# The first row's choice of experts in two parts, and a norm's factors moved among the rows

### What does this kernel compute?

```python
def peer_ffn(h, w_q, sub_keys, u, v):            # T = 256 tokens, 8 heads, K = 16, NK = 128 keys
    q = (xt @ w_q).reshape(T, PEER_HEADS, 2, PEER_HALF)
    sc = jnp.einsum('thcd,hckd->thck', q, sub_keys)
    s1, i1 = lax.top_k(sc[:, :, 0], K)
    s2, i2 = lax.top_k(sc[:, :, 1], K)
    cand = (s1[..., :, None] + s2[..., None, :]).reshape(T, PEER_HEADS, K * K)
    cand_idx = (i1[..., :, None] * NK + i2[..., None, :]).reshape(T, PEER_HEADS, K * K)
    top_s, top_pos = lax.top_k(cand, K)
    idx = jnp.take_along_axis(cand_idx, top_pos, axis=-1)
    gate = jax.nn.softmax(top_s, axis=-1)
    hid = gelu(einsum('tkd,td->tk', u[idx], xt))
    return einsum('tk,tkd->td', gate * hid, v[idx])
```

### What was edited?

For the first row of each layer, the best 8 of each half of the keys give 8 by 8 sums, from which the best eight experts are taken; a semaphore of its own, `expert_early`, lets GpSimd issue their gathers. Then the weight unit is split, and the other eight experts are taken from the 16 by 16 sums. For both, the sums are laid out as two blocks of 16 by 8, so that places decode alike, with a second table of marks (`iota_pos`). The norm's factors are applied to tile 0 here, and to tile 1 at a slot of row 6 (slots are counted over the layer's gathers). GpSimd's loop over pairs of rows has its first pair written out.

```diff
+EARLY_ROWS = 8
+        iota_pos = inv_freq
@@ gathers (GpSimd)
-                with pool.Fori(0, ROWS // 2) as i:
+                def two_rows(pair, i):
                     for par in range(2):
-                        pool.wait_ge(expert_ready, i * 2 + (layer * (ROWS + 1) + par + 1))
+                        if pair == 0 and par == 0:
+                            pool.wait_ge(expert_early, layer + 1)
+                        else:
+                            pool.wait_ge(expert_ready, i * 2 + (layer * (ROWS + 1) + 2 * pair + par + 1))
                         for k in range(TOPK):
+                            if (pair, par, k) == (0, 0, EARLY_ROWS):
+                                pool.wait_ge(expert_ready, layer * (ROWS + 1) + 1)
                             slot = k % SLOTS
...
+                two_rows(0, 0)
+                with pool.Fori(0, ROWS // 2 - 1) as i:
+                    two_rows(1, i)
@@ VectorE
-            def row_gain(n):
+            def row_gain(n, t):
                 wait_gain(dve, n)
-                for t in range(NT):
-                    ins = V.tensor_tensor(xn[:, t, :], xn[:, t, :], gain[:, ROW_OF[n] % 2, :], ALU.mult)
-                link(ins)
+                link(V.tensor_tensor(xn[:, t, :], xn[:, t, :], gain[:, ROW_OF[n] % 2, :], ALU.mult))
...
+                def sums(of, n):
+                    half = n // EARLY_ROWS
+                    shape = [P, half, n, EARLY_ROWS]
+                    return V.tensor_tensor(of[:, 0:n * n].rearrange("p (c a b) -> p c a b", c=half, a=n),
+                                           top_v[:, 0, 0:n].unsqueeze(1).unsqueeze(3).to_broadcast(shape),
+                                           top_v[:, 1, 0:n].rearrange("p (c b) -> p c b", c=half).unsqueeze(2).to_broadcast(shape), ALU.add)
+
+                def places(at):
+                    V.tensor_scalar(sel_ab[:, 0, at], sel_p[:, at], 3, TOPK - 1, ALU.logical_shift_right, ALU.bitwise_and)
+                    return V.tensor_scalar(sel_ab[:, 1, at], sel_p[:, at], KEYS + EARLY_ROWS - 1, None, ALU.bitwise_and)
+
+                def first_pick():
+                    flat = [cand[:, i].rearrange("p a b -> p (a b)") for i in range(2)]
+                    whole, early, late = slice(0, TOPK), slice(0, EARLY_ROWS), slice(EARLY_ROWS, TOPK)
+
+                    def experts(at, n):
+                        count = at.stop - at.start
+                        shape = [P, count, n]
+                        link(V.tensor_copy(sel_f[:, :, at], sel_ab[:, :, at]))
+                        for c, marks in enumerate((iota, iota_pos)):
+                            ins = V.tensor_tensor(hot[:, c, at, 0:n], ... marks ..., ALU.is_equal)
+                        link(ins)
+                        for c in range(2):
+                            ins = V.tensor_tensor(hot[:, c, at, 0:n], hot[:, c, at, 0:n], ... top_f ..., ALU.mult)
+                        link(ins)
+                        link(V.tensor_reduce(sel_i[:, :, at], hot[:, :, at, 0:n], AX_X, ALU.add))
+                        return V.scalar_tensor_tensor(expert[0][:, at], sel_i[:, 0, at], float(KEYS), sel_i[:, 1, at], ALU.mult, ALU.add)
+
+                    link(V.tensor_copy(st[:, 0], score[:, 0, :].rearrange("p (c k) -> p c k", c=2)))
+                    for c in range(2):
+                        ins = V.max(top_v[:, c, early], st[:, 0, c])
+                    link(ins)
+                    sums(flat[0], EARLY_ROWS)
+                    for c in range(2):
+                        ins = V.max_index(top_i[:, c, early], top_v[:, c, early], st[:, 0, c])
+                    link(ins)
+                    link(V.max(sel_s[:, early], flat[0][:, 0:EARLY_ROWS * EARLY_ROWS]))
+                    V.tensor_copy(top_f[:, :, early], top_i[:, :, early])
+                    link(V.max_index(sel_p[:, early], sel_s[:, early], flat[0][:, 0:EARLY_ROWS * EARLY_ROWS]))
+                    link(places(early))
+                    experts(early, EARLY_ROWS).then_inc(expert_early, 1)
+
+                    split(first_unit + 4)
...
...
+                    V.tensor_scalar(neg_top[:, :], sel_s[:, 0:1], -1.0, None, ALU.mult).then_inc(sel_ready, 1)
+                    link(V.max_index(sel_p[:, late], sel_s[:, late], flat[1]))
+                    link(places(late))
+                    experts(late, TOPK).then_inc(expert_ready, 1)
...
-                for n in pick(0, 0):
-                    picked(0, n)
-                split(first_unit + 4)
-                row_gain((N_PEER0, N_PEER1)[layer])
+                if layer == 0:
+                    V.tensor_copy(iota_pos[:, 0:EARLY_ROWS], iota[:, 0:EARLY_ROWS])
+                    link(V.tensor_scalar(iota_pos[:, EARLY_ROWS:], iota[:, EARLY_ROWS:], float(KEYS - EARLY_ROWS), None, ALU.add))
+                first_pick()
+                row_gain((N_PEER0, N_PEER1)[layer], 0)
                 weigh(0, 0)
...
+                    if slot == PROJ_AT + PROJ_SLOTS + 4:
+                        row_gain((N_PEER0, N_PEER1)[layer], 1)
```

More of the change, by code:

```diff
@@ L501, in build @@
         exp_ready = sem("exp_ready")
+        expert_early = sem("expert_early")
         expert_ready = sem("expert_ready")
@@ L567, in gathers @@
                 done = layer * ROWS * TOPK
-                with pool.Fori(0, ROWS // 2) as i:
+                def two_rows(pair, i):
                     for par in range(2):
-                        pool.wait_ge(expert_ready, i * 2 + (layer * (ROWS + 1) + par + 1))
+                        if pair == 0 and par == 0:
+                            pool.wait_ge(expert_early, layer + 1)
+                        else:
+                            pool.wait_ge(expert_ready, i * 2 + (layer * (ROWS + 1) + 2 * pair + par + 1))
                         for k in range(TOPK):
+                            if (pair, par, k) == (0, 0, EARLY_ROWS):
+                                pool.wait_ge(expert_ready, layer * (ROWS + 1) + 1)
                             slot = k % SLOTS
-                            pool.wait_ge(slot_free, i * (2 * TOPK) + (done + SLOTS * layer + par * TOPK + k + 1))
+                            pool.wait_ge(slot_free, i * (2 * TOPK) + (done + SLOTS * layer + (2 * pair + par) * TOPK + k + 1))
                             pool.sem_inc(gather_turn, 1)
@@ L1464, in peer, with order @@
                 CHOICE = 28
+                def order(row, n):
+                    return row * CHOICE + (layer * (ROWS * CHOICE + 2) - (CHOICE - 2) + n)
+                def sums(of, n):
[4 more added lines that the diff above has]
+                                           top_v[:, 1, 0:n].rearrange("p (c b) -> p c b", c=half).unsqueeze(2).to_broadcast(shape), ALU.add)
@@ new lines, in places @@
+                def places(at):
[9 more added lines that the diff above has]
+                        for c, marks in enumerate((iota, iota_pos)):
+                            ins = V.tensor_tensor(hot[:, c, at, 0:n], sel_f[:, c, at].unsqueeze(2).to_broadcast(shape),
+                                                  marks[:, 0:n].unsqueeze(1).to_broadcast(shape), ALU.is_equal)
+                        link(ins)
+                        for c in range(2):
+                            ins = V.tensor_tensor(hot[:, c, at, 0:n], hot[:, c, at, 0:n],
+                                                  top_f[:, c, 0:n].unsqueeze(1).to_broadcast(shape), ALU.mult)
+                        link(ins)
[15 more added lines that the diff above has]
+                    split(first_unit + 4)
+                    for c in range(2):
+                        ins = V.match_replace(st[:, 1, c], top_v[:, c, early], st[:, 0, c], LOWEST)
+                    link(ins)
+                    for c in range(2):
+                        ins = V.max(top_v[:, c, late], st[:, 1, c])
+                    link(ins)
+                    sums(flat[0], TOPK)
+                    for c in range(2):
+                        ins = V.max_index(top_i[:, c, late], top_v[:, c, late], st[:, 1, c])
+                    link(ins)
+                    V.tensor_copy(top_f[:, :, late], top_i[:, :, late])
+                    link(V.match_replace(flat[1], sel_s[:, early], flat[0], LOWEST))
+                    link(V.max(sel_s[:, late], flat[1]))
+                    V.tensor_scalar(neg_top[:, :], sel_s[:, 0:1], -1.0, None, ALU.mult).then_inc(sel_ready, 1)
+                    link(V.max_index(sel_p[:, late], sel_s[:, late], flat[1]))
+                    link(places(late))
+                    experts(late, TOPK).then_inc(expert_ready, 1)
@@ L1488, in pick @@
                     yield 9
-                    step(V.tensor_tensor(cand[:, 0], top_v[:, 0].unsqueeze(2).to_broadcast([P, TOPK, TOPK]),
-                                         top_v[:, 1].unsqueeze(1).to_broadcast([P, TOPK, TOPK]), ALU.add))
+                    step(sums(flat[0], TOPK))
                     for c in range(2):
@@ L1506, in pick @@
                     yield 18
```

(12 more changed lines are left out.)

### Where does the old version spend its time?

How to read it: one execution, slowest core, us unless ns; L and a number is a source line. 1 busy time by engine, 2 the same in 40 slices (tenths; PEclk the granted TensorE clock), 3 DMA queues, 4 the chain that set the end, 5 groups by cost and what they waited for, 6 DMA issues and landing times.

```text
span 2459.3 us, 28039 instructions
## 1 busy us (share of the span) xinstructions
PE 2135.1 (87%) x9222; PEld 1397.5 (57%) x9222; DVE 1721.0 (70%) x3650; ACT 782.9 (32%) x1437; POOL 606.1 (25%) x520
## 2 busy tenths in 40 slices
PE   7999899999999889887777878999798987777877
PEld 7999789989777544432222227977554532222324
DVE  5455665558555778888787876646778887878785
ACT  4334653346664222221111115344322211111114
POOL 0000000000100445544434430000244544443440
PEclk9999999999999899999999999999899999999999
DMA  6554335544324899999999994543799999999994
GB/s 249 184 186 171 120 105 187 188 162 172 120 69 148 351 420 414 408 421 418 416 409 409 417 418 181 188 154 142 281 419 413 409 419 420 415 408 417 405 421 165
DMA packets 101192, 726.65 MB, mean 295 GB/s; under 512 B 11616, under 2 KB 11744, under 8 KB 13280
## 3 DMA queue, kind: packets, MB, share of 16 engines
q0 software_dynamic: 74016, 539.00, 53.3%
q1 hardware_dynamic: 25200, 181.41, 20.6%
q10 hardware_dynamic: 1872, 4.88, 0.6%
HBM read 724.21 MB, written 1.05 MB: 295 GB/s over the span
## 4 chain that ended last, share of the span: by engine, by line
PE 45%; DVE 18%; DMA 18%; issue 14%; ACT 4%; POOL 2%; DVEq 0%; POOLq 0%; ACTq 0%
PE bank L1641 44%; DMA arena<-in_uv,expert 17%; DVE arena L1542 3%; DVE arena L1585 2%; POOL arena L578 2%; DVE lw_rounded L1060 1%; ACT w_hi L628 1%; DVE arena L1519 1%; DVE arena L1515 1%; DVE top_i L1493 1%; DVE sel_i L1521 1%; DVE arena L1484 1%; DVE top_i L1482 1%; ACT xn L666 1%; DVE top_v L1487 1%
## 5 line engine op out<-in xcount | busy, mean ns | idle before, releaser
L1641 PE MATMUL bank<-arena 128*128 128x512 f32 (+2 forms) x2472 | 1076.8, 571 | 243.8 <-DVE arena L1542 240.7
L1641 PEld LDWEIGHTS bank<-arena 128*128 128x128 f32 (+1 forms) x2472 | 429.4, 195 | 816.3 <-DVE arena L1542 506.9
L578 POOL DMA_INDIRECT arena<-in_uv,expert x512 | 595.3, 1163 | 1181.1 <-PE bank L1641 628.4
L1585 DVE SCALAR_TENSOR_TENSOR arena<-arena,xn 128x1024 f32<-128x1024 f32 x512 | 627.1, 1225 | 237.4 <-DMA arena<-in_uv,expert 223.8
L1060 DVE TENSOR_TENSOR lw_rounded<-lw,w_hi 128x2048 fp32r<-128x2048 f32 x169 | 389.2, 2306 | 229.7 <-ACT w_hi L628 226.6
L1641 PE MATMUL bank<-xT_hi,w_hi 128*128 128x256 f32 x1352 | 419.6, 310 | 16.8 <-DVE lw_rounded L1060 8.8
L984 ACT ACTIVATE act_h<-hid 128x1 f32<-128x1 f32 x512 | 103.8, 203 | 1022.3 <-DVE arena L1585 1021.9
L628 ACT ACTIVATE w_hi<-lw 128x2048 fp32r<-128x2048 f32 x169 | 322.9, 1916 | 280.7 <-PE bank L1641 249.8
L1641 PE MATMUL bank<-xT_hi,lw_rounded 128*128 128x256 f32 x1352 | 384.8, 285 | 0.0
L1641 PE MATMUL bank<-xT_lo,w_hi 128*128 128x256 f32 x1352 | 384.7, 285 | 0.0
L1641 PEld LDWEIGHTS bank<-xT_hi,w_hi 128*128 128x128 f32 x1352 | 261.0, 193 | 38.8 <-issue 26.5
(11 more groups left out here) (201 smaller groups left out, 1495.9 us busy)
## 6 DMA issues: line engine op xcount, KB each, us to landing
lw<-in_units SPq DMA_DIRECT2D x171, 1024.0 KB, 4.8
arena<-in_uv,expert POOLq DMA_INDIRECT x512, 11.8
wide<-in_wide POOLq DMA_DIRECT2D x2, 1024.0 KB, 10.5
gain<-in_gains ACTq DMA_DIRECT2D x4, 512.0 KB, 6.6
h<-in_x SPq DMA_DIRECT2D x2, 512.0 KB, 6.3
arena<-in_ret_consts ACTq DMA_DIRECT2D x1, 1024.0 KB, 6.1
out<-xn SPq DMA_DIRECT2D x2, 512.0 KB, 2.6
consts<-in_consts ACTq DMA_DIRECT2D x1, 592.5 KB, 5.9
```

Of the source, the lines that this page charges most:

```text
L578: nc.gpsimd.indirect_dma_start(out=rows_uv[:, slot, :], out_offset=None, in_=table, in_offset=bass.IndirectOffsetOnAxis(ap=expert[par][:, ...
L1585: V.scalar_tensor_tensor(rows_uv[:, slot, 0:D], rows_uv[:, slot, 0:D], 1.0, xn[:, tile, :], ALU.mult, ALU.mult, accum_out=hid[par][:, k:k ...
L1641: return nc.tensor.matmul(o, lhsT, rhs, start=start, stop=stop, **more)
```

### How long did it take before?

| | us |
|---|---|
| median of three runs | 2457.98 (2455.86 to 2458.98) |
| profiled execution | 2461.43 |
| its span | 2459.3 |
| TensorE busy in it | 2135.1 |
| VectorE busy | 1721.0 |
| GpSimd busy | 606.1 |
| queue of the gathers | 539.00 MB, 53.3% of 16 DMA engines' span |

### What was predicted before the run?

The prediction took DMA to set the pace once a layer's gathers run (419 GB/s, share 1.01). Earlier starts of 5.1 + 4.9 us less 2 x 1.6 us gave 6.8 us: 2450.8 us predicted, range 2446.5 to 2454.5.

### Did it help?

| | before | after |
|---|---|---|
| median, us (12 runs each, same chip) | 2458.52 | 2451.02 |
| lowest to highest | 2454.75 to 2462.78 | 2447.25 to 2454.17 |
| span of the profiled execution | 2459.3 | 2451.8 |
| TensorE busy in it | 2135.1 | 2135.8 |
| VectorE busy | 1721.0 | 1724.3 |

A forecast was written before the change was run, and what follows sets the result against it.

The forecast's parts named there:

- 10.0 us of earlier gather starts: At each layer's start: the first gather issues about 5.1 us earlier in layer 1 and 4.9 in layer 0.
- 3.2 us taken off for a weight unit's load: At the gathers' start: first data meets the second half of a weight unit's load, so 1.6 us a layer is deducted.
- Its own sum of 6.8 us: Whole kernel: net gain over both layers, 5.1 + 4.9 - 2 x 1.6 = 6.8 us.
- The early choice takes 3.8 us instead of 8.9.: First row's choice on VectorE: 3.8 us instead of 8.9 us until GpSimd may issue the first gather.
- What starts the stream earlier ends the kernel earlier.: Each layer's gathers: DMA sets the pace at 419 GB/s, so an earlier start carries to the end if unbroken.
- The split moves forward: Ahead of the rows: third early head and first GELU start sooner; slot 0 frees about as much earlier as gathers begin.
- The strongest way to the other side: Slots come free no sooner, the queue runs dry after eight gathers, both layers lose the gain: 2458.5 us; within 0.2% had 0.19.
- Tile 1's factors are off the path.: Tile 1's norm factors, half of 2.35 us on VectorE, fall where VectorE has idle time.
- 1.6 us a layer are lost to the weight unit's load.: At the gathers' start: a weight unit loading at 352 GB/s meets the first gathers' data; 1.6 us a layer is lost.

### Why was the prediction right, and which terms were mis-sized?

The forecast was 2450.8 us, from 10.0 us of earlier gather starts less 3.2 us taken off for a weight unit's load. (Its own sum of 6.8 us, taken from the 2457.98 us of before, gives 2451.2.) The measured time was 2451.02 us (7.5 us less than the 2458.52 us of before on the same chip, with 5.4 to 9.1 us inside the 95% interval). **The main cause: the stream of gathers, which keeps all DMA engines full at 419 GB/s to the layer's end, is issued 5.0 us earlier in each layer and is 4.4 and 4.0 us ahead 16 us after the choice begins; and slot 0, the first of the eight buffers, comes back 6.5 and 5.5 us earlier, so the stream doesn't break.** The stretch from the first choice's first operation to the last dot product fell by as much, from 671.03 to 666.72 us in layer 0 and from 671.24 to 667.07 us in layer 1.

- *The early choice takes 3.8 us instead of 8.9.* Right: the early eight experts are written 3.9 us after the copy that begins the choice. The first gather goes out 5.03 and 5.04 us earlier, where 4.9 and 5.1 were said.
- *What starts the stream earlier ends the kernel earlier.* Right. With GpSimd made to wait for all sixteen experts, all else as in the changed kernel, the gathers were issued 8.1 us later and the stretches became 5.3 and 5.5 us longer (ratio to before 1.0007). With the split put ahead of the early part's last operations the gathers were issued 2.2 us later and the stretches were 2.0 and 1.1 us longer, which is no clear excess over the 1.2 and 1.6 us by which stretches differed without a known cause.
- *The split moves forward and brings the third early head (the last of the three whose scores TensorE computes ahead of the rows), the first GELU and slot 0 with it.* Right, and the gain needs it: with the split put behind both parts of the choice, the early gathers went out just as early, but the ninth came 24.8 us after the first instead of 17.0, the engines fell to 127 and 66 GB/s in the two windows of 2 us behind the eighth gather's data, and the ratio was 0.9996. Without the early split the early issue brings nothing, then. What the early split brings alone isn't shown: no kernel with it kept the start of before. The forecast said that slot 0 comes back about as much earlier as the gathers begin; it came back 0.4 to 1.4 us more. The forecast hadn't seen that the third head would also run faster, 8.4 us from the start of the split that it waits for to ScalarE's first move of its products instead of 10.5 in layer 0, since TensorE no longer stands idle for 4.4 us ahead of it and keeps its full clock.
- *The strongest way to the other side: the queue runs dry after eight gathers, since VectorE finishes the late part before its first dot product.* The outcome is what the kernel with the late split shows, but by another wait. There the first dot product was done at 813.5 us, and the first GELU waited until 822.9 us for the third head's move and the load of its table. In the changed kernel too ScalarE was free for the first GELU only at 818.95 us, 1.3 us after the first dot product.
- *Tile 1's factors are off the path.* Right as to the gain: put back, they left the stretches within 0.5 us and the time no longer (ratio 0.9956); moved alone they brought nothing (1.0009). Whether they cost a few tenths isn't settled.
- *1.6 us a layer are lost to the weight unit's load.* The mechanism was right, the net size wrong: 5.03 less 4.31 and 5.04 less 4.17 are 0.7 and 0.9 us. The load was all but through 9.05 and 9.24 us after the copy, and the gathers' first bytes came only then, 3.8 and 3.6 us earlier than before for an issue that was 5.0 us earlier. So 1.2 and 1.5 us were lost there, close to the forecast. What it left out is that part of this comes back: before, the gathers started slowly, at 147 and then 229 GB/s in two windows of 1 us, and 0.57 MB in their first 2 us; after, two gathers were issued and the third had begun to be when the load ended (layer 0), and they moved 0.81 MB (layer 0) and 0.79 MB (layer 1) in their first 2 us, which is 0.6 and 0.5 us of the steady rate. The Trainium skill ("DMA: Bandwidth & Descriptors", Issuing engines are not separate DMA queues) says that transfers started by different engines run on the same 16 DMA engines and interleave. The trace agrees for the next unit's load, which moved 0.75 MB between 818 and 822 us beside 0.96 MB of gathers; for the first unit it shows no sharing, since between 810 and 811 us its load alone moved the 434 GB/s, with the first gather issued at 807.78 us and no byte of it moved before 811.8 us.
- *What the forecast left out.* It took nothing off outside the two layers' stretches; the profiles show 1.0 us more there, 0.58 us of it behind the last dot product, where a chain of 96 TensorE products took 24.22 us at a mean granted clock of 0.91 instead of 23.66 us at 0.93. Nothing shows this to be the change's doing: with the early choice and tile 1's factors put back they took 23.70 us, with the split ahead of the early part's end 23.66 us, and in the kernel with the factors alone moved, without the early choice, 24.77 us. Between the layers it was 267.5 to 269.3 us in the eight profiles, against 267.71 here. The 1.0 us offset the term above, and the total came closer to the measured one than its terms did: two stretches gave 8.5 us, not 6.8. That the forecast hit the median within 0.2 us is partly luck.

### What carries over to other kernels?

Where a stage is bound by a saturated DMA stream, a gain at its start is carried to its end only if the buffers come back as much earlier; count from the first issue to the first reuse (17 to 20 us kept the engines full here) and compare with the time that the buffers' data take (20 us; 24.8 us was too much). Where a stream now starts during another transfer, look up by queue when that transfer's last bytes land and when the stream's first bytes come; its issue time alone says too much (5.0 us earlier in issue were 3.8 and 3.6 us in data here). And where whole times differ by several us between executions for reasons ahead of the change, compare the stretch from the change's first operation to the stage's last, and find how far the same stretch differs without a change (up to 0.4 us for the changed kernel profiled twice, 1.2 and 1.6 us between two kernels that were expected to be equal).

### What did the runs show of the hardware that I had not expected?

- The operations of the choice don't shrink with their size alone. Finding the best eight took 0.43 us on 256 sums and 0.23 us on 64, the sums themselves 0.42 and 0.22 us, and casts or shifts of 8 to 32 numbers mostly 0.17 us each (one cast 0.24 us).
- GpSimd's gather instruction takes longer while VectorE runs the split of a weight unit (a two-input operation on 2048 fp32 numbers a partition). In the changed kernel the first gather of layer 1 is issued at 1742.13 us, inside the split (1741.20 to 1743.49), and takes 2.20 us; in the kernel before it is issued at 1751.08 us, inside the split (1750.08 to 1752.37), and takes 2.14 us. Both end 0.85 us after the split. In all five profiles whose first gathers are issued inside a split they took 2.09 to 2.20 us; in the three with the split elsewhere 0.98 to 1.14 us. The instruction took 0.93 us at the least.
- The gathers' first bytes came 0.7 us after the first gather instruction's end before (12.1 and 12.8 us after the copy); in the changed kernel they came 1.9 us after it in layer 0, when the weight unit's load was through.
- The first copy of the first choice began anywhere between 798.1 and 802.8 us in eight profiled executions; ahead of it the kernels differ only by two operations of 0.17 us.
